# Hidden products in one fp32 form, modulation over four column groups, one gather plan for both layers

## The chip, the cores and the metric

The kernel runs on one core of one Trainium2 chip. The metric is the time of one execution on the device, in microseconds (us).

## The reference

One inference step of a backbone with two layers, D = 1024, on 128 context tokens and 512 latent tokens. Layer 0 mixes tokens by a gated linear recurrence in two directions, layer 1 by windowed attention; after each comes PEER, a retrieval over 128 x 128 experts of one neuron. Each sub-layer is modulated by six vectors that a linear map makes of the conditioning vectors.

```python
for i in range(DEPTH):
    mod_p = (cond_ctx @ ada_w[i] + ada_b[i]).reshape(1, N_MOD, 1, D_MODEL)
    mod_s = (cond_lat @ ada_w[i] + ada_b[i]).reshape(Bs, N_MOD, 1, D_MODEL)
...
def _peer(x, w_q, sub_keys, u, v):
    q = (x @ w_q).reshape(T, PEER_HEADS, 2, PEER_DQ_HALF)
    s = jnp.einsum('thpd,hpnd->thpn', q, sub_keys, preferred_element_type=jnp.float32)
    s1, i1 = lax.top_k(s[:, :, 0], PEER_TOPK)
    s2, i2 = lax.top_k(s[:, :, 1], PEER_TOPK)
...
    best, pos = lax.top_k(cand, PEER_TOPK)
    eidx = jnp.take_along_axis(cidx, pos, axis=-1)
    gate = jax.nn.softmax(best, axis=-1)
...
        hb = jax.nn.gelu(jnp.einsum('tkd,td->tk', u[ib], xb), approximate=False)
        return jnp.einsum('tk,tkd->td', gb * hb, v[ib])
```

## The kernel before

The program is a row of stages, each a block that all engines enter and leave together: recurrence (`rec_mixer`), output projection, PEER of layer 1, attention, output projection, PEER of layer 2. (The text counts the layers from 1.) PEER treats its 640 tokens in two ways. Two tiles of 128 tokens go by gather: GpSimd fetches the rows of u and v of each chosen expert (`Gather.issue`), VectorE takes dot products and weighted sums, two rows at a time (`Gather.pair`, lines 821 to 835), 128 pairs and one call more per layer. The other three tiles, 384 tokens (`TD`), go densely: the products of h with all 16384 rows of u, in 128 tiles of 128 experts, then GELU, then times a dense matrix of gates, then products with v.

PEER has four stages. `peer_scores` makes h and the scores. `peer_select` finds the best 16 of 256 candidates per head on VectorE; meanwhile TensorE makes the first 60 u tiles in layer 1, 72 in layer 2, and gather pairs run in the places that `pairs` gives, (2, 2, 3) per token tile in layer 1 and (2, 1, 3) in layer 2. `peer_gates` builds the gate matrix: VectorE makes one-hot vectors (lines 1223 to 1227) for eight tokens, a unit `n` of 48; TensorE multiplies them, two matmuls per token (lines 1245 and 1247), with a part of a u tile woven in behind each; ScalarE copies the result (line 1272) and stores it. In all 36 u tiles and 20 gather pairs run here. `peer_experts` makes the u tiles left over (`late`: 32 in layer 1, 20 in layer 2), loads the stored ones from `hidden`, multiplies by the gates on VectorE (line 1445, `gated`) and accumulates the output on TensorE (line 1369), six fp32 matmuls of 512 columns per tile.

A u tile is a product in three bf16 parts: `HiddenStream` loads it in fp32 into one of four slots `ust`, ScalarE copies the high half (`take_high`, line 888), VectorE subtracts for the low half (`take_low`, line 895), and TensorE does 8 x 3 matmuls of 384 columns (line 929). A slot is free again when its low half is taken:

```python
            if m >= self.RAW:
                sp.wait_ge(self.ul, m - self.RAW + 1)
```

`Modulation` makes the six modulation vectors in 48 pieces of 128 columns, in groups of four pieces. A piece is eight fp32 matmuls with the two conditioning vectors as weights (line 78), which add up in partitions 0 and 1 of PSUM. ScalarE copies a group's rows (line 99), TensorE turns them into columns (`turn`, line 88), and VectorE adds the bias at the end (line 104). Layer 1's first 16 pieces run at the kernel's start, behind the sums of squares of the first norm (line 144); its other 32 in the last head of the recurrence, between the head's levels; layer 2's 48 in layer 1's selection.

Of the kernel before, what the change touches and what calls it, by code (L numbers as in the profile page):

```python
# [8 lines left out]
P = 128  # L9
# [5 lines left out]
NMOD = 6  # L15
RH = 8
# [29 lines left out]
class Modulation:  # L46
# [4 lines left out]
    def __init__(self, nc, cst, ada_w, adab, modT, slots, row_ps, rows, col_ps, first, last, tag):  # L51
# [10 lines left out]
        self.loaded = self.made = 0  # L62

# [7 lines left out]
    def pe(self, pe):  # L71
# [23 lines left out]
    def act(self, act, g):  # L95
# [3 lines left out]
        self.nc.scalar.activation(self.rows[0:2, g % 2, :], self.row_ps[g % 2][0:2, :], ACT.Copy).then_inc(self.copied, 1)  # L99
# [114 lines left out]
def rec_mixer(nc, cst, modT, w_in_d, gn_in, masks_in, st_in, st_out, yT, ada_w, adab_in, consts):  # L214

    Q_, FF_, FB_, G_, V_ = range(5)
    with nc.cleanup_on_exit(), ExitStack() as ctx:
# [5 lines left out]
        rows = [sb(f"rec_rows{i}", [2, 2, BANK]) for i in range(2)]  # L223
# [27 lines left out]
        ones_set = sem("rec_ones_set")  # L251
        small_in = sem("rec_small_in")
# [391 lines left out]
def peer_scores(nc, cst, modT, wqk, h_hi, h_lo, hx, room, vals, idxs, eh, tag):  # L644
# [3 lines left out]
    with nc.cleanup_on_exit(), ExitStack() as ctx:  # L648
# [74 lines left out]
        def _(act):  # L723
# [4 lines left out]
            eh.take_high(act, eh.DEPTH)  # L728
# [19 lines left out]
        def _(dve):  # L748
# [4 lines left out]
            eh.take_low(dve, eh.DEPTH)  # L753
# [97 lines left out]
class HiddenStream:  # L851
# [5 lines left out]
    def __init__(self, nc, ctx, uT, h_hi, h_lo, hid, late, tag):  # L857
# [1169 lines left out]
```

## Time and profile before

| what | value |
|---|---|
| median of 3 runs | 4509.74 us |
| lowest, highest | 4503.81, 4512.46 us |
| profiled execution | 4501.2 us |
| its span | 4499.6 us |
| TensorE matmul busy | 4024.4 us (89%) |
| VectorE busy | 3047.2 us (68%) |
| ScalarE busy | 1009.9 us (22%) |
| mean granted TensorE clock | 0.954 |
| HBM traffic over the span | 245 GB/s |

PE is TensorE's matmuls, PEld its weight loads, DVE VectorE, ACT ScalarE, POOL GpSimd, SP the engine that issues most transfers. An fp32 matmul stands in the trace as two records. The records of matmuls overlap their successors, so that a rate is read from the distance of starts.

### The profile page before, as it was taken

Reading aid. Unit: us, or ns where it says so; the run is one execution under the profiler, and the core shown is the slowest. Engines: PE = TensorE matmul, PEld = TensorE weight load, DVE = VectorE, ACT = ScalarE, POOL = GpSimd, SP = SyncE. Lnnn points to the kernel's source line nnn. Section 1 sums busy time; section 2 is a strip of 40 time slices with the busy share of each in tenths; the row PEclk is TensorE's granted clock in tenths of the full one; section 3 lists DMA queues with packets and bytes.
Section 4 is the critical chain, followed back from the end, with each engine's and each line's share of the span. In section 5 each row is a group of like instructions: output and inputs, shape, how many; then the busy total and the mean of one; then the engine's idle time right before and its main releaser. Section 6 shows DMA issues by size and latency. Waiting matters only on the chain. (4 is left out here: it accounts for less than half of the span.)

```text
span 4499.6 us, 53630 instructions
## 1 busy us (share of the span) xinstructions
PE 4024.4 (89%) x18814; PEld 2311.2 (51%) x18814; DVE 3047.2 (68%) x6376; ACT 1009.9 (22%) x1597; POOL 703.9 (16%) x548
## 2 busy tenths in 40 slices
PE   7999989989987789999998877998887779989998
PEld 5667765556554445444444555554544445434443
DVE  1666634678889867766554675468898968756664
ACT  2111102123344411100002253213334541000000
POOL 0000000013221122322210000002221113322220
PEclk9999999999988899999998899999998889999999
DMA  4111231189978899999971000117887879999994
GB/s 148 49 47 47 71 133 66 42 323 377 373 293 319 315 364 370 379 389 390 393 293 51 24 1 33 65 42 290 321 304 296 324 300 399 410 374 406 403 404 187
DMA packets 294097, 1104.11 MB, mean 245 GB/s; under 512 B 30960, under 2 KB 133488, under 8 KB 224880
## 3 DMA queue, kind: packets, MB, share of 16 engines
q0 software_dynamic: 74752, 539.00, 30.1%
q1 hardware_dynamic: 142512, 312.35, 19.3%
q10 hardware_dynamic: 76608, 249.86, 14.5%
q8 instruction: 129, 2.11, 0.2%
q14 instruction: 96, 0.79, 0.0%
HBM read 1006.72 MB, written 94.37 MB: 245 GB/s over the span
## 5 line engine op out<-in xcount | busy, mean ns | idle before, releaser
L809 POOL DMA_INDIRECT room_p<-in_uv,ga_eidx_p x512 | 686.2, 1340 | 3103.1 <-DVEq L836 1944.6
L1369 PE MATMUL ex_psF_p<-ex_vst_p,ex_gh_p 128*128 128x512 f32 x1848 | 813.6, 596 | 14.7 <-DVE ex_gh_p L1445 8.6
L835 DVE SCALAR_TENSOR_TENSOR ga_acc_p<-room_p,ga_ge_p,ga_acc_p 128x1024 f32<-128x1024 f32 x504 | 625.0, 1281 | 21.1 <-issue 0.9
L821 DVE CUSTOM_DVE_ANT_0 room_p<-room_p,hx_p 128x1024 f32<-128x1024 f32 x512 | 605.5, 1218 | 14.5 <-DMA room_p<-in_uv,ga_eidx_p 10.9
L1369 PEld LDWEIGHTS ex_psF_p<-ex_vst_p,ex_gh_p 128*128 128x128 f32 x1848 | 351.4, 191 | 442.7 <-issue 431.0
L1369 PE MATMUL ex_psF_p<-eh_ust_p,ex_gh_p 128*128 128x512 f32 x1224 | 536.5, 597 | 14.5 <-DVE ex_gh_p L1445 14.5
L929 PE MATMUL sl_psH_p<-h_hi_p,eh_uhi_p 128*128 128x384 bf16 x1056 | 351.5, 333 | 82.1 <-DVE eh_ulo_p L895 57.2
L895 DVE TENSOR_TENSOR eh_ulo_p<-eh_ust_p,eh_uhi_p 128x1024 bf16<-128x1024 f32 x256 | 311.0, 1224 | 127.7 <-ACT eh_uhi_p L888 110.0
L1369 PEld LDWEIGHTS ex_psF_p<-eh_ust_p,ex_gh_p 128*128 128x128 f32 x1224 | 234.1, 192 | 311.7 <-issue 311.6
L929 PE MATMUL sl_psH_p<-h_lo_p,eh_uhi_p 128*128 128x384 bf16 x1056 | 350.9, 332 | 0.0
L929 PE MATMUL sl_psH_p<-h_hi_p,eh_ulo_p 128*128 128x384 bf16 x1056 | 350.6, 332 | 0.0
L847 ACT ACTIVATE ga_ge_p<-ga_h_p 128x2 f32<-128x2 f32 x256 | 50.9, 199 | 1266.2 <-PE ex_psF_p L1369 1127.3
L1245 PE MATMUL gt_ps_p<-gt_ohh_p,gt_oh_p 128*128 128x128 bf16 x768 | 184.8, 241 | 130.9 <-DVEq L1228 130.9
L693 PE MATMUL ps_psA_p<-room_p,ps_wst_p 128*128 128x128 f32 (+1 forms) x1024 | 286.4, 439 | 16.3 <-ACTq L137 16.3
L888 ACT ACTIVATE eh_uhi_p<-eh_ust_p 128x1024 bf16<-128x1024 f32 x256 | 269.7, 1055 | 130.8 <-issue 118.6
L366 PE MATMUL rec_psA<-rec_hT,rec_wst 128*128 128x128 f32 (+1 forms) x1024 | 291.2, 437 | 4.0 <-ACTq L137 3.2
L1272 ACT ACTIVATE gt_gs_p<-gt_ps_p 128x1024 f32<-128x1024 f32 x96 | 189.2, 1971 | 256.9 <-PE gt_ps_p L1247 256.9
L1445 DVE TENSOR_TENSOR ex_gh_p<-ex_est_p,ex_gst_p 128x384 f32<-128x384 f32 x204 | 111.4, 559 | 194.5 <-DMA ex_est_p<-hidden 98.3
L828 DVE TENSOR_TENSOR ga_ge_p<-ga_ge_p,ga_gsel_p 128x2 f32<-128x2 f32 x256 | 41.1, 161 | 296.1 <-ACT ga_ge_p L847 276.2
L929 PE MATMUL gt_psH_p<-h_hi_p,eh_uhi_p 128*128 128x384 bf16 x576 | 209.2, 363 | 20.2 <-ACT eh_ge_p L917 13.7
L693 PEld LDWEIGHTS ps_psA_p<-room_p,ps_wst_p 128*128 128x128 f32 x1024 | 154.7, 194 | 127.9 <-issue 124.9
L929 PE MATMUL gt_psH_p<-h_lo_p,eh_uhi_p 128*128 128x384 bf16 x576 | 208.9, 363 | 0.0
(247 smaller groups left out, 5620.8 us busy)
## 6 DMA issues: line engine op xcount, KB each, us to landing
eh_ust_p<-in_uT SPq DMA_DIRECT2D x256, 512.0 KB, 8.1
ex_vst_p<-in_uv ACTq DMA_DIRECT2D x154, 512.0 KB, 8.5
eh_ust_p<-in_uv ACTq DMA_DIRECT2D x102, 512.0 KB, 8.5
gates<-gt_gs_p ACTq DMA_DIRECT2D x24, 2048.0 KB, 7.8
ex_gst_p<-gates SPq DMA_DIRECT2D x128, 384.0 KB, 15.1
hidden<-eh_ge_p ACTq DMA_DIRECT2D x204, 192.0 KB, 6.1
ex_est_p<-hidden SPq DMA_DIRECT2D x204, 192.0 KB, 14.5
rec_wst<-in_ada_w SPq DMA_DIRECT2D x48, 512.0 KB, 4.2
```

Of the source, the lines that this page charges most:

```text
L366: last = nc.tensor.matmul(out, lhs, rhs, start=(k == 0), stop=(k == KD - 1))
L693: last = nc.tensor.matmul(psA[s % 2][:, col], wst[s][:, k, :], hT[:, k, tok], start=(k == 0), stop=(k == KD - 1))
L809: self.nc.gpsimd.indirect_dma_start(self.slot[s % self.RING], None, self.uv, bass.IndirectOffsetOnAxis(self.eidx[:, s:s + 1], 0)).then_inc ...
L821: nc.vector.tensor_tensor_reduce(out=row, in0=row, in1=self.hx[:, s // W, :], scale=1.0, scalar=0.0, op0=ALU.mult, op1=ALU.add, accum_out= ...
L835: nc.vector.scalar_tensor_tensor(acc[:], row, self.gw[:, s:s + 1], acc[:], op0=ALU.mult, op1=ALU.add)
L888: self.nc.scalar.activation(self.u_hi[m % self.DEPTH][:], self.ust[m % self.RAW][:], ACT.Copy).then_inc(self.uh, 1)
L895: self.nc.vector.tensor_tensor(self.u_lo[m % self.DEPTH][:], self.ust[m % self.RAW][:], self.u_hi[m % self.DEPTH][:], ALU.subtract).then_i ...
L929: return nc.tensor.matmul(ps, a[:, m // 3, :], b[:, m // 3, :], start=(m == 0), stop=(m == 3 * KD - 1))
L1245: nc.tensor.matmul(o, oh2[n % 3][:, x // 2, :, x % 2], ohh[n % 3][:, x // 2, :, x % 2], start=True, stop=False)
L1272: nc.scalar.activation(gs[b % 2][:, :, TI * q:TI * q + TI].rearrange("p j t -> p t j"), ps[n % 3][:], ACT.Copy).then_inc(ev, 1)
L1369: last = nc.tensor.matmul(psF[:, t, x, :], gh[n % 3][:, P * t:P * t + P], vbuf[vslot[n]][:, BANK * x:BANK * x + BANK], start=(n == 0), sto ...
L1445: nc.vector.tensor_tensor(gh[n % 3][:].rearrange("p (b t) -> p b t", t=TB), src[:].rearrange("p (b t) -> p b t", t=TB), gst[n // J % 2][:, ...
```

## The change

1. u tiles of the selection and gate stages are multiplied in fp32 straight from `ust`: eight matmuls of 384 columns with `h_all`, an fp32 copy of h made once per layer in `eh_spare`. No halves are made there, and a slot is free when the product is done (`hp`). The late tiles keep three bf16 parts; their halves lie in `eh_spare` too, so the first of them is made when the last early product is done, in the expert stage.
2. In the gate stage a u matmul follows every third gate matmul instead of a smaller one following each.
3. In a modulation piece the matmuls for k = 0 to 7 write to partitions 0, 32, 64, 96 in turn. ScalarE copies four strips per group, and `turn` multiplies with `pick`, which adds the four up. At the start eight pieces run ahead of the sums of squares, and TensorE waits for `picked`.
4. Layer 2 takes `tiles` = 60 and `pairs` = (2, 2, 3) as layer 1.

The diff, cut to its core:

```diff
@@ Modulation
+    def clear(self, dve):
+        for g in range(2):
+            self.nc.vector.memset(self.rows[:, g, :], 0.0)
+        dve.drain().then_inc(self.cleared, 1)
...
         for k in range(KD):
-            last = self.nc.tensor.matmul(self.row_ps[g % 2][0:2, P * j:P * j + P], self.cst.cond[:, k, :],
-                                         self.slots[n % depth][:, k, :], start=(k == 0), stop=(k == KD - 1))
+            q = COLS * (k % (P // COLS))
+            last = self.nc.tensor.matmul(self.row_ps[g % 2][q:q + 2, P * j:P * j + P], self.cst.cond[:, k, :],
+                                         self.slots[n % depth][:, k, :], start=(k < P // COLS), stop=(k >= KD - P // COLS))
...
-            last = self.nc.tensor.matmul(self.col_ps[:, self.GROUP * g + j, :], self.rows[0:2, g % 2, P * j:P * j + P],
-                                         self.cst.ident[0:2, 0:2], start=True, stop=True)
+            last = self.nc.tensor.matmul(self.col_ps[:, self.GROUP * g + j, :], self.rows[:, g % 2, P * j:P * j + P],
+                                         self.cst.pick[:], start=True, stop=True)
...
-        self.nc.scalar.activation(self.rows[0:2, g % 2, :], self.row_ps[g % 2][0:2, :], ACT.Copy).then_inc(self.copied, 1)
+        for q in range(0, P, COLS):
+            last = self.nc.scalar.activation(self.rows[q:q + 2, g % 2, :], self.row_ps[g % 2][q:q + 2, :], ACT.Copy)
+        last.then_inc(self.copied, 1)
@@ rec_mixer
-            pe.wait_ge(const_in, 64)
+            pe.wait_ge(picked, 1)
             pe.wait_ge(ones_set, 1)
-            norm.pe(pe)
             pe.wait_ge(sil, 1)
             for n in range(split):
+                if n == split // 2:
+                    norm.pe(pe)
                 early.pe(pe)
@@ peer_scores
-            eh.take_high(act, eh.DEPTH)
+            nc.scalar.activation(eh.h_all, hT[:, :, 0:TD], ACT.Copy)
...
-            eh.take_low(dve, eh.DEPTH)
@@ HiddenStream
         for m in range(self.loads, min(upto, NK)):
-            if m >= self.RAW:
-                sp.wait_ge(self.ul, m - self.RAW + 1)
+            n = m - self.RAW
+            if n >= self.early:
+                sp.wait_ge(self.ul, n - self.early + 1)
+            elif n >= 0:
+                sp.wait_ge(self.hp, n + 1)
...
+            self.landed(act, m)
+            act.wait_ge(self.hp, max(self.early, m - self.DEPTH + 1))
+            self.nc.scalar.activation(self.u_hi[n % self.DEPTH], self.ust[m % self.RAW][:], ACT.Copy).then_inc(self.uh, 1)
...
+    def pe_part(self, pe, m, k):
+        if k == 0:
+            self.landed(pe, m)
             if m >= 2:
                 pe.wait_ge(self.hg, m - 1)
-        last = hidden_product(self.nc, self.psH[m % 2][:, 0:TD], self.u_hi[m % self.DEPTH], self.u_lo[m % self.DEPTH],
-                              self.h_hi, self.h_lo, i)
-        if i == 3 * KD - 1:
+        last = self.nc.tensor.matmul(self.psH[m % 2][:, 0:TD], self.ust[m % self.RAW][:, k, :], self.h_all[:, k, :],
+                                     start=(k == 0), stop=(k == KD - 1))
+        if k == KD - 1:
             last.then_inc(self.hp, 1)
@@ peer_select
-                eh.take_high(act, m + eh.DEPTH)
...
+            if mod:
+                mod.clear(dve)
...
-            def spent(us):
-                clock[0] += us
-                while eh.lows < tiles and eh.lows * span <= clock[0] * tiles:
-                    eh.take_low(dve, eh.lows + 1)
@@ peer_gates
-                eh.take_low(dve, woven + (2 * TI * (n + 2) - 1) // PARTS + 1)
...
+            def part(pe, i):
+                if i % 3 == 0:
+                    eh.pe_part(pe, woven + i // PARTS, i % PARTS // 3)
@@ peer_experts
             for n in range(2):
                 v(n)
+            eh.take_high(act, eh.DEPTH)
             gelu(0)
...
         def _(dve):
+            eh.take_low(dve, eh.DEPTH)
             for n in range(NK):
@@ peer
-    tiles, pairs = (60, (2, 2, 3)) if ada else (72, (2, 1, 3))
+    tiles, pairs = 60, (2, 2, 3)
```

How the order of instructions moves, at three places. First TensorE at the very start of the program (L144, after the change L157, are the sums of squares; L78, then L87, the modulation matmuls; L88, then L97, the turns). Before:

```order
L144 MATMUL rec_psA<-yT,ones 128x128
L144 MATMUL rec_psA<-yT,ones 128x512
L78 MATMUL rec_psB<-rec_wst,cond 2x128 x48
L88 MATMUL rec_psB<-ident,rec_rows 128x2 x4
L78 MATMUL rec_psB<-rec_wst,cond 2x128 x32
L88 MATMUL rec_psB<-ident,rec_rows 128x2 x4
```

After:

```order
L87 MATMUL rec_psB<-rec_wst,cond 2x128 x48
L97 MATMUL rec_psB<-pick,rec_rows 128x2 x4
L87 MATMUL rec_psB<-rec_wst,cond 2x128 x16
L157 MATMUL rec_psA<-yT,ones 128x128
L157 MATMUL rec_psA<-yT,ones 128x512
```

Six pieces, a turn and two pieces now stand ahead of the sums of squares, which were first.

Second, TensorE in the gate stage, where the units begin (L929, then L933, is the u product; L1245 and L1247, then L1247 and L1249, the gate matmuls). Before:

```order
L1245 MATMUL gt_ps_p<-gt_ohh_p,gt_oh_p 128x128
L929 MATMUL gt_psH_p<-h_hi_p,eh_uhi_p 128x384
L1247 MATMUL gt_ps_p<-gt_ohl_p,gt_oh_p 128x128
L929 MATMUL gt_psH_p<-h_lo_p,eh_uhi_p 128x384
L1245 MATMUL gt_ps_p<-gt_ohh_p,gt_oh_p 128x128
L929 MATMUL gt_psH_p<-h_hi_p,eh_ulo_p 128x384
```

After:

```order
L1247 MATMUL gt_ps_p<-gt_ohh_p,gt_oh_p 128x128
L933 MATMUL gt_psH_p<-eh_spare_p,eh_ust_p 128x384
L1249 MATMUL gt_ps_p<-gt_ohl_p,gt_oh_p 128x128
L1247 MATMUL gt_ps_p<-gt_ohh_p,gt_oh_p 128x128
L1249 MATMUL gt_ps_p<-gt_ohl_p,gt_oh_p 128x128
L933 MATMUL gt_psH_p<-eh_spare_p,eh_ust_p 128x384
```

Each gate matmul had a bf16 u matmul behind it; now one fp32 u matmul stands behind every third.

Third, VectorE in the same stage, from the third unit on (L1223 to L1227 make the one-hots; L821 to L835, then L839 to L853, are a gather pair). Before:

```order
L1227 TENSOR_TENSOR gt_ohl_p<-gt_ohl_p,pk_p 128x1024
L895 TENSOR_TENSOR eh_ulo_p<-eh_ust_p,eh_uhi_p 128x1024
L821 ISA room_p,ga_h_p<-room_p,hx_p 128x1024
L821 ISA ga_h_p 128x1
L821 ISA room_p,ga_h_p<-room_p,hx_p 128x1024
L821 ISA ga_h_p 128x1
L828 TENSOR_TENSOR ga_ge_p<-ga_ge_p,ga_gsel_p 128x2
L835 SCALAR_TENSOR_TENSOR ga_acc_p<-room_p,ga_ge_p,ga_acc_p 128x1024 x2
```

After:

```order
L1227 TENSOR_TENSOR gt_ohl_p<-gt_ohl_p,pk_p 128x1024
L839 ISA room_p,ga_h_p<-room_p,hx_p 128x1024
L839 ISA ga_h_p 128x1
L839 ISA room_p,ga_h_p<-room_p,hx_p 128x1024
L839 ISA ga_h_p 128x1
L846 TENSOR_TENSOR ga_ge_p<-ga_ge_p,ga_gsel_p 128x2
L853 SCALAR_TENSOR_TENSOR ga_acc_p<-room_p,ga_ge_p,ga_acc_p 128x1024 x2
```

The subtraction that stood between one-hots and pair is gone; the rest keeps its order.

## Rows read from the trace of the kernel before

**Rows 1.** Busy time by stage: stretch, length, each engine's busy us (instructions), clock, DMA.
```profile
545.00:640.70 95.70, 83.76 (x714) 65.63 (x713) 48.35 (x95) 8.03 (x12) 2.16 (x4) 0.96 0.49 165
907.70:1273.90 366.20, 347.06 (x2313) 211.88 (x2313) 306.26 (x685) 118.23 (x179) 100.54 (x62) 0.98 0.94 364
1273.90:1586.40 312.50, 229.04 (x1632) 145.67 (x1633) 265.97 (x369) 147.10 (x140) 47.57 (x40) 0.83 0.79 301
1586.40:2383.00 796.60, 789.15 (x2304) 367.33 (x2305) 505.71 (x723) 59.16 (x141) 187.54 (x154) 0.99 0.93 361
3046.00:3388.90 342.90, 296.94 (x1737) 171.32 (x1738) 299.25 (x668) 130.24 (x187) 89.02 (x54) 0.97 0.83 316
3388.90:3698.90 310.00, 223.81 (x1633) 143.22 (x1634) 265.90 (x369) 147.07 (x140) 47.95 (x40) 0.85 0.80 303
3698.90:4477.00 778.10, 751.55 (x2019) 342.33 (x2020) 509.10 (x739) 42.49 (x122) 213.55 (x162) 0.98 0.96 375
```

**Rows 2.** Waits of PE in layer 1's gate stage: us in total, times, longest.
```profile
PE gt_ps_p L1245 <- DVEq L1228: 63.9, 27, 5.3
```

**Rows 3.** Waits of PE in layer 2's selection.
```profile
PE sl_psH_p L929 <- DVE eh_ulo_p L895: 41.5, 25, 3.0
```

**Rows 4.** Waits of DVE in the last head, 545 to 636 us.
```profile
DVE rec_acc L567 <- PE rec_psB L375: 18.0, 6, 4.9
DVE rec_rs L630 <- PE rec_psB L438: 11.9, 2, 7.9
DVE rec_sto L609 <- PE rec_psB L419: 6.0, 1, 6.0
```

**Rows 5.** The chain that ended last: start us, us, what.
```profile
3716.93 5.15 PE ex_psF_p L1369 x12
3722.08 3.90 PE ex_psH_p L929 x24
```

**Rows 6.** VectorE's groups in layer 1's gate stage: busy us, mean ns, idle before.
```profile
L895 DVE TENSOR_TENSOR eh_ulo_p<-eh_ust_p,eh_uhi_p 128x1024 bf16<-128x1024 f32 x36 | 44.1, 1226 | 31.7 <-ACT eh_uhi_p L888 28.3
```

**Rows 7.** ScalarE's groups in layer 1's selection.
```profile
L888 ACT ACTIVATE eh_uhi_p<-eh_ust_p 128x1024 bf16<-128x1024 f32 x60 | 63.4, 1057 | 54.7 <-issue 50.3 <-PE sl_mod_ps_p L78 2.4 <-DMA eh_ust_p<-in_uT 1.0
L99 ACT ACTIVATE sl_rows_p<-sl_mod_ps_p 2x512 f32<-2x512 f32 x12 | 6.8, 570 | 0.0
```

**Rows 8.** Waits of PE in layer 1's selection: us in total, times, longest.
```profile
PE sl_psH_p L929 <- DVE eh_ulo_p L895: 15.7, 10, 5.8
```

**Rows 9.** PE in layer 1's selection in order of time, one modulation piece.
```profile
923.95 1.91 PE L78 MATMUL sl_mod_ps_p<-sl_wst_p,cond 128*2 128x128 f32 x16
925.79 0.34 PE L929 MATMUL sl_psH_p<-h_hi_p,eh_uhi_p 128*128 128x384 bf16 x1
```

**Rows 10.** The kernel's first 62 us in order of time.
```profile
17.81 10.96 PE L144 MATMUL rec_psA<-yT,ones 128*128 128x128 f32 x32 [17.81 <-DMA iota<-in_iota]
...
39.27 1.05 PE L88 MATMUL rec_psB<-ident,rec_rows 2*128 2x2 f32 x8
...
40.25 7.15 PE L78 MATMUL rec_psB<-rec_wst,cond 128*2 128x128 f32 x64
...
61.78 0.19 DVE L104 TENSOR_TENSOR modT<-rec_psB,rec_adab 128x32 f32<-128x32 f32 x1 [27.80 <-PE rec_psB L88]
```

**Rows 11.** Last one-hot product of each unit, layer 1: ns min/median/max, first and last start.
```profile
L1227 DVE TENSOR_TENSOR gt_ohl_p<-gt_ohl_p,pk_p x48: 681/684/685, 1276.2 to 1555.0; 128x1024 bf16<-128x1024 bf16 x48
```

**Rows 12.** PE in layer 1's gate stage in order of time: start us, us.
```profile
1439.61 0.29 PE L1245 MATMUL gt_ps_p<-gt_ohh_p,gt_oh_p 128*128 128x128 bf16 x1 [5.28 <-DVEq L1228]
...
1440.43 0.31 PE L1245 MATMUL gt_ps_p<-gt_ohh_p,gt_oh_p 128*128 128x128 bf16 x1
...
1446.34 0.22 PE L1245 MATMUL gt_ps_p<-gt_ohh_p,gt_oh_p 128*128 128x128 bf16 x1
...
1446.56 0.22 PE L1247 MATMUL gt_ps_p<-gt_ohl_p,gt_oh_p 128*128 128x128 bf16 x1
```

**Rows 13.** Transfers of the u tiles, L880, from issue to landing.
```profile
DMA to landing us min/median/max: 3.1/8.1/36.2
```

More of the change, by code:

```diff
@@ L15 @@
 NMOD = 6
+COLS = 32
 RH = 8
@@ L222, in rec_mixer @@
         adab = sb("rec_adab", [P, NMOD * KD, 2])
-        rows = [sb(f"rec_rows{i}", [2, 2, BANK]) for i in range(2)]
+        rows = [sb(f"rec_rows{i}", [P, 2, BANK]) for i in range(2)]
         wst = sb("rec_wst", [P, 5, KD, P])
@@ L251, in rec_mixer @@
         ones_set = sem("rec_ones_set")
+        picked = sem("rec_picked")
         small_in = sem("rec_small_in")
@@ L509, in _ @@
             nc.vector.memset(cst.ones[:], 1.0)
+            early.clear(dve)
+            later.clear(dve)
             dve.drain().then_inc(ones_set, 1)
             dve.wait_ge(const_in, 64)
+            nc.vector.tensor_reduce(cst.pick[:], cst.ident[:].rearrange("p (j c) -> p c j", c=COLS)[:, 0:2, :], AX, ALU.add)
+            dve.drain().then_inc(picked, 1)
             dve.wait_ge(adab_sem, 16)
@@ L861, in __init__ @@
         self.order = list(range(late, NK)) + list(range(late))
-        self.early = NK - late
+        self.late, self.early = late, NK - late
         self.loads = self.highs = self.lows = 0
         self.ust = [sb(f"eh_ust{s}", [P, KD, P]) for s in range(self.RAW)]
-        self.u_hi = [sb(f"eh_uhi{s}", [P, KD, P], BF16) for s in range(self.DEPTH)]
-        self.u_lo = [sb(f"eh_ulo{s}", [P, KD, P], BF16) for s in range(self.DEPTH)]
+        self.h_all = spare[:].rearrange("p (k t) -> p k t", t=TD)
+        halves = spare[:].bitcast(BF16).rearrange("p (s k e) -> p s k e", k=KD, e=P)
+        self.u_hi = [halves[:, s] for s in range(self.DEPTH)]
+        self.u_lo = [halves[:, self.DEPTH + s] for s in range(self.DEPTH)]
         self.ge = [sb(f"eh_ge{s}", [P, TD]) for s in range(2)]
@@ L899, in pe @@
-    def pe(self, pe, m):
-        for i in range(3 * KD):
-            self.pe_part(pe, m, i)
-    def pe_part(self, pe, m, i):
-        if i == 0:
-            pe.wait_ge(self.ul, m + 1)
+        for n in range(self.highs, min(upto, self.late)):
+            m = self.early + n
+            self.landed(act, m)
+            act.wait_ge(self.hp, max(self.early, m - self.DEPTH + 1))
+            self.nc.scalar.activation(self.u_hi[n % self.DEPTH], self.ust[m % self.RAW][:], ACT.Copy).then_inc(self.uh, 1)
+            self.highs = n + 1
@@ new lines, in take_low @@
+    def take_low(self, dve, upto):
+        for n in range(self.lows, min(upto, self.late)):
+            dve.wait_ge(self.uh, n + 1)
+            self.nc.vector.tensor_tensor(self.u_lo[n % self.DEPTH], self.ust[(self.early + n) % self.RAW][:],
+                                         self.u_hi[n % self.DEPTH], ALU.subtract).then_inc(self.ul, 1)
+            self.lows = n + 1
+    def pe(self, pe, m):
+        for k in range(KD):
+            self.pe_part(pe, m, k)
+    def pe_part(self, pe, m, k):
+        if k == 0:
+            self.landed(pe, m)
@@ L923, in finish @@
             act.wait_ge(self.sv[s], 16 * ((self.early - s + 1) // 2))
-def hidden_product(nc, ps, hi, lo, h_hi, h_lo, m):
-    a, b = ((hi, h_hi), (hi, h_lo), (lo, h_hi))[m % 3]
-    return nc.tensor.matmul(ps, a[:, m // 3, :], b[:, m // 3, :], start=(m == 0), stop=(m == 3 * KD - 1))
 def hidden_products(nc, ps, hi, lo, h_hi, h_lo):
     for m in range(3 * KD):
-        last = hidden_product(nc, ps, hi, lo, h_hi, h_lo, m)
+        a, b = ((hi, h_hi), (hi, h_lo), (lo, h_hi))[m % 3]
+        last = nc.tensor.matmul(ps, a[:, m // 3, :], b[:, m // 3, :], start=(m == 0), stop=(m == 3 * KD - 1))
     return last
```

57 lines of the change are left out of this document (16 added, 41 removed).

## The prediction

> **What bounds the kernel now.** I read the busy time by stage first [rows 1]. TensorE is busy for 751 of 778 us in the second expert stage, 789 of 797 us in the first, 347 of 366 us in the first selection. In these stages a matmul added or removed moves the end. Three stages are different. In both gate stages (312.5 and 310.0 us) TensorE is busy for only 229 and 224 us and VectorE for 266, with TensorE's granted clock at 0.83 and 0.85: there the list of waits says that TensorE waits for VectorE's one-hots, 63.9 us in 27 waits [rows 2]. In layer 2's selection TensorE waits 41.5 us for the low halves that VectorE makes [rows 3]. The last head of the recurrence (545 to 641 us) has TensorE at 83.8 us and VectorE at 48.4 us, and VectorE's longest waits are for TensorE [rows 4]. So the same edit, which takes work from VectorE and gives work to TensorE, must be costed with opposite signs by stage.
>
> **The product of a u tile.** Today a tile is 24 bf16 matmuls of 384 columns and takes 3.90 us; six fp32 matmuls of 512 columns take 5.15 us [rows 5]. Eight fp32 matmuls of 384 columns stream the same 6 x 512 = 3072 columns, so a tile will take 5.15 us, 1.25 us more. In return a tile costs VectorE one subtraction less (1.226 us, [rows 6]) and ScalarE one copy less (1.06 us, [rows 7]).
>
> **Layer 1's selection, 60 tiles.** +60 x 1.25 = +75.0 us. The waits for the low half go: -15.7 us [rows 8]. The modulation is the next term. Nothing else comes near: VectorE is left with 306 - 60 x 1.23 = 232 us, and the DMA moves 364 GB/s now and would move less per us.
>
> **Modulation.** A piece is eight fp32 matmuls, 16 records, and costs TensorE 925.79 - 923.95 = 1.84 us [rows 9]. The change puts successive k into the column groups 0, 32, 64 and 96. What overlap this gives no row of this kernel shows, so it is bounded: 1.84 us (none) and 0.46 us (four at once). I take the middle way from how the records lie: each fp32 matmul is two records on the same columns of the array, and they follow each other. Issued in order, the second of k must wait for the first of k, so only it and the first of k+1 can run together: eight steps instead of 16, 0.97 us per piece with the last record, so -0.87 us. In selection: 48 x 0.87 = -41.8 us. ScalarE now makes four copies of 0.57 us per group of pieces instead of one [rows 7], 2.3 us, while a group takes TensorE four to five tiles: hidden. Sum for layer 1's selection: 75.0 - 15.7 - 41.8 = **+17.5 us**.
>
> TensorEngine Tiling (Array Packing), section Theoretical Speedup, in the Trainium skill promises up to four times for a stationary side of 32 or fewer columns. By that rule a piece would be 0.46 us and selection alone 24 us shorter than in my sum. No row of before can confirm it; it is rival B.
>
> **Start of the kernel.** TensorE begins at 17.81 us with the sums of squares (10.9 us, in part at half clock), runs 16 pieces and four turns, and VectorE has the modulation at 61.78 us [rows 10]. Afterwards TensorE waits for `picked` (one small reduction behind the same DMA, under 1 us later), and half the pieces go ahead of the sums. 16 x 0.87 = -14 us. Against this: each turn comes two pieces after its group, 1.9 us, while four copies take 2.3 us, and the last turn has nothing ahead of it: +4 us with the later start. **-10 us**, bounds 0 and -20 (pieces 5 to 15 must still arrive: five slots).
>
> **Last head.** 32 pieces x 0.87 = 28 us of TensorE's time go. VectorE's waits for TensorE there are 18.0 us for the level tiles, 11.9 for the last sums, 6.0 for the states, and less for two other steps [rows 4]; some remain because every level must go VectorE, TensorE, VectorE. I take **-22 us**, bounds 0 and -32.
>
> **Gate stages, one per layer.** VectorE's last product for a unit first starts at 1276.2 and for the 48th unit at 1555.0: 5.93 us a unit, 285 us for 48 [rows 11]. Per layer 32 of the 36 subtractions lie in them, 1.226 us each in records that overlap a little: -37 us of VectorE, and about 4 us of its 28.3 us of waits for ScalarE [rows 6]; the rest of these waits stand at the stage's end, behind stores that stay. VectorE then needs 285 - 41 = 244 us, 5.1 us a unit. Can TensorE follow? Now a gate matmul and a u matmul take 0.22 us together (1446.34 to 1446.56), which leaves 0.06 us for the gate matmul [rows 12]. A unit afterwards is 5.33 fp32 matmuls (3.43 us) and 16 gate matmuls, ten of them back to back. Lower bound 16 x 0.06: 4.4 us. Upper bound by the nearest row with a full set of weights for few columns, eight records in 0.98 us, 0.12 each [rows 10]: 5.4 us. I stand near the lower end, 4.6 us, since its row has the operand type and the shape of these very matmuls. TensorE is then almost as full as VectorE, and units with a gather pair are long on VectorE (three buffers smooth this only in part): I give back 5 us. **-36 us each, -72 us.** Low end of the gain 0, high end 41 each.
>
> **Expert stages.** The first late tiles' halves are no longer made ahead, since their buffers hold h. TensorE's first product waits for one copy (1.06 us), one subtraction (1.23 us) and the hand-overs: **+2.7 us** in layer 1 and again in layer 2. The gates' transfer into the first product of the output is due later and stays covered.
>
> **Layer 2 takes tiles = 60.** Selection: 72 tiles x 3.90 = 280.8 us become 60 x 5.15 = 309.0 us, and 41.5 us of waits go: **-13.3 us**. Twelve tiles move into its expert stage, whose plan is then layer 1's, and that stage lasts 796.6 us where layer 2's lasts 778.1 [rows 1]: +18.5, with the start **+21.2 us**. That is less than 12 x 3.90 = 46.8, because layer 2 now spends about 25 us waiting for stored tiles.
>
> **Sum.** -10 - 22 + 17.5 - 72 + 2.7 - 13.3 + 21.2 = -75.9 us. The profiled execution took 4501.2 us, so 4425.3; the median of the runs is 8.5 us above it, so **4434 us**, -1.7%. Changes within 0.2% (9 us) can't be told from none.
>
> **Rivals.**
> - A, as above: 0.50, own range 4410 to 4458.
> - B, all four column groups run together (0.46 us a piece): selection another -24, start and last head -5 together, since arrivals and VectorE end these next. 4405 us. The separate columns speak for it, the pairs of records against it. 0.17.
> - C, the groups don't run together. Selection +41.8, start +10, last head +22: 4434 + 74 = 4508 us, no measurable change. For it: today's records of a piece are spaced evenly at 1.84 / 16 = 0.115 us, as streaming alone would give, and whether two such streams can be fed at once no row shows. 0.12.
> - D, TensorE bounds the gate stages. After a wait of 5.28 us today two pairs take 0.82 us (1439.61 to 1440.43), 0.41 each against 0.22, the lower of the clock's two levels [rows 12]; at that rate a unit would be about 9 us. If the clock keeps its mean of 0.83 (a third of the time at half), 48 units take about as long as now and both -36 are gone: 4506. Halfway: 4470. Against it: the long waits come from units with a pair, and they shrink from 5 to about 1 us when TensorE's unit grows from 3.5 to 4.6. 0.14.
> - E, the slower side: u slots. A slot is now free only when the product is done, not when the halves are taken, so a load has three tiles to land: 3 x 5.15 = 15.5 us in layer 2's selection. Today the median landing is 8.1 us, the longest 36.2 [rows 13]. With landings of L a tile takes L / 3: the balance of -76 is used up over the 120 selection tiles at 0.63 us a tile, so at L = 17.4 us; at 19 us the kernel takes 4434 + 140 = 4574. The median and a lighter DMA in layer 2's selection (316 GB/s) speak against it. 0.07.
>
> **Range and chances.** A, B, most of D and nearly all of C lie in 4395 to 4508. Faster by over 0.2%: A, B and most of D, 0.78. Same: C and the end of D, 0.12. Slower: E, and C or D with something on top, 0.10.
>
> **What the profile after should show.** Tiles of L933 spaced at 5.15 us in both selections, with no waits of TensorE for u. Pieces of L87 at about 0.97 us: 0.5 means B, 1.84 means C. The first selection about 384 us, layer 2's about 330, the gate stages about 276, expert stages near 800 both, with TensorE's clock in the gate stages above 0.9 (near 0.83 with units of 6 us means D). The modulation at about 52 us instead of 61.78. Waits of TensorE for `eh_ust` of several us per tile would be E. I would be most wrong if the gate stages don't shrink.

## The result, and the profile after

The changed kernel takes **4384.35 us** (median of 4 runs, 4378.52 to 4390.22) against 4506.77 us for the kernel before on the same chip: ratio 0.9729, 95% interval 0.9712 to 0.9746. The prediction said 4434 us with a range from 4395 to 4508. The direction was right, the gain was 122 us instead of 76, and the time lies 11 us below the range. The profiled execution has a span of 4377.0 us.

Below are the windows of the changed kernel by stage, in the columns of [rows 1]: the last head, then selection, gates and experts of layer 1, then of layer 2.

```profile
536.00:610.00 74.00, 50.97 (x720) 40.05 (x720) 48.41 (x95) 22.30 (x36) 2.16 (x4) 0.85 0.65 232
872.70:1238.60 365.90, 361.38 (x1833) 207.54 (x1833) 239.69 (x628) 80.44 (x155) 74.60 (x62) 0.99 0.94 362
1238.60:1514.70 276.10, 253.73 (x1344) 147.06 (x1344) 226.11 (x335) 115.17 (x107) 46.94 (x40) 0.96 0.91 346
1514.70:2309.40 794.70, 786.97 (x2303) 366.77 (x2304) 506.77 (x724) 59.71 (x142) 187.66 (x154) 1.00 0.94 361
2971.80:3287.00 315.20, 313.19 (x969) 184.53 (x969) 238.50 (x624) 52.23 (x107) 75.62 (x62) 0.99 0.89 337
3287.00:3561.20 274.20, 251.70 (x1344) 146.27 (x1344) 226.17 (x335) 115.14 (x107) 47.35 (x40) 0.97 0.92 351
3561.20:4353.60 792.40, 788.93 (x2303) 367.76 (x2304) 506.81 (x724) 59.58 (x142) 188.22 (x154) 0.99 0.94 362
```

Set beside [rows 1], and with the modulation at 51.3 us instead of 61.8 and at 600.2 instead of 634.6 in the last head:

| term | predicted | measured |
|---|---|---|
| start | -10 | -10.5 |
| last head | -22 | -24 |
| layer 1 selection | +17.5 | -0.3 |
| layer 1 gates | -36 | -36.4 |
| layer 1 experts | +2.7 | -1.9 |
| layer 2 selection | -13.3 | -27.7 |
| layer 2 gates | -36 | -35.8 |
| layer 2 experts | +21.2 | +14.3 |

Two rows miss by 18 and 14 us, two more by 5 and 7. A stage is counted from its first product to the first product of the next, and the rows of the gates and experts must be read with that in mind: the section on why the prediction was right or wrong takes them apart. In both selections TensorE is now busy nearly all the time (361 of 366 us, 313 of 315), so what a u tile and a piece cost there can be read off directly. TensorE in layer 1's selection, in order of time (start us, us, what):

```profile
885.53 0.62 PE L87 MATMUL sl_mod_ps_p<-sl_wst_p,cond 128*2 128x128 f32 x16
886.08 5.43 PE L933 MATMUL sl_psH_p<-eh_spare_p,eh_ust_p 128*128 128x384 f32 x16
891.43 0.62 PE L87 MATMUL sl_mod_ps_p<-sl_wst_p,cond 128*2 128x128 f32 x16
```

From start to start a piece is 886.08 - 885.53 = 0.55 us where the kernel before had 1.84 [rows 9]; 0.97 was predicted. A tile with the step into the next piece is 891.43 - 886.08 = 5.35 us; from one record of a tile to the next it is 0.322 us, so a tile by itself is 16 x 0.322 = 5.15. The waits that the change was to remove are gone: the list of TensorE's waits in the gate stage now begins with

```profile
PE gt_ps_p L1247 <- DVEq L1228: 7.2, 5, 2.0
PE gt_psH_p L933 <- ACT eh_ge_p L942: 4.4, 6, 1.8
```

against 63.9 us in [rows 2], and there is no wait for the low half in either selection [rows 3, 8].

### The profile page after: what moved, and what is told of

It is laid out like the page before. It is cut to its first block and busy times, and to the rows that moved or that the text cites. A ratio compares the mean times of both kernels' runs of the same rounds, so it can differ in the third digit from the quotient of the medians.

```text
span 4377.0 us, 50040 instructions
## 1 busy us (share of the span) xinstructions
PE 4093.4 (94%) x17278; PEld 2310.6 (53%) x17278; DVE 2834.8 (65%) x6191; ACT 868.7 (20%) x1479; POOL 638.1 (15%) x548
## 5 line engine op out<-in xcount | busy, mean ns | idle before, releaser
L827 POOL DMA_INDIRECT room_p<-in_uv,ga_eidx_p x512 | 620.4, 1212 | 3068.6 <-DVEq L854 1921.5
L933 PE MATMUL sl_psH_p<-eh_spare_p,eh_ust_p 128*128 128x384 f32 x1920 | 638.6, 492 | 23.5 <-PEq L667 23.2
L853 DVE SCALAR_TENSOR_TENSOR ga_acc_p<-room_p,ga_ge_p,ga_acc_p 128x1024 f32<-128x1024 f32 x504 | 625.2, 1282 | 21.5 <-issue 1.3
L839 DVE CUSTOM_DVE_ANT_0 room_p<-room_p,hx_p 128x1024 f32<-128x1024 f32 x512 | 605.9, 1220 | 33.5 <-DMA room_p<-in_uv,ga_eidx_p 18.8
L933 PEld LDWEIGHTS sl_psH_p<-eh_spare_p,eh_ust_p 128*128 128x128 f32 x1920 | 364.0, 192 | 275.1 <-issue 37.6
L933 PE MATMUL gt_psH_p<-eh_spare_p,eh_ust_p 128*128 128x384 f32 x1152 | 494.5, 520 | 12.5 <-ACT eh_ge_p L942 9.0
L1368 PE MATMUL ex_psF_p<-eh_ust_p,ex_gh_p 128*128 128x512 f32 x1152 | 499.6, 592 | 0.0
L955 PE MATMUL ex_psH_p<-h_hi_p,eh_spare_p 128*128 128x384 bf16 x1024 | 263.3, 330 | 21.6 <-DVE eh_spare_p L920 21.6
L381 PEld LDWEIGHTS rec_psA<-rec_hT,rec_wst 128*128 128x128 f32 x1024 | 150.8, 193 | 97.2 <-issue 92.3
L933 PEld LDWEIGHTS gt_psH_p<-eh_spare_p,eh_ust_p 128*128 128x128 f32 x1152 | 181.6, 194 | 34.0 <-issue 18.7
L920 DVE TENSOR_TENSOR eh_spare_p<-eh_ust_p,eh_spare_p 128x1024 bf16<-128x1024 f32 x64 | 78.0, 1224 | 146.6 <-ACT eh_spare_p L914 146.6
L955 PE MATMUL ex_psH_p<-h_lo_p,eh_spare_p 128*128 128x384 bf16 x512 | 169.2, 331 | 0.0
```

The source lines that it names most:

```text
L381: last = nc.tensor.matmul(out, lhs, rhs, start=(k == 0), stop=(k == KD - 1))
L827: self.nc.gpsimd.indirect_dma_start(self.slot[s % self.RING], None, self.uv, bass.IndirectOffsetOnAxis(self.eidx[:, s:s + 1], 0)).then_inc ...
L839: nc.vector.tensor_tensor_reduce(out=row, in0=row, in1=self.hx[:, s // W, :], scale=1.0, scalar=0.0, op0=ALU.mult, op1=ALU.add, accum_out= ...
L853: nc.vector.scalar_tensor_tensor(acc[:], row, self.gw[:, s:s + 1], acc[:], op0=ALU.mult, op1=ALU.add)
L920: self.nc.vector.tensor_tensor(self.u_lo[n % self.DEPTH], self.ust[(self.early + n) % self.RAW][:], self.u_hi[n % self.DEPTH], ALU.subtrac ...
L933: last = self.nc.tensor.matmul(self.psH[m % 2][:, 0:TD], self.ust[m % self.RAW][:, k, :], self.h_all[:, k, :], start=(k == 0), stop=(k == ...
```

## The experiments

Twelve kernels ran, each beside the kernel before. Stage lengths are from first product to first product of the next stage, in each one's profiled execution; the experts' end with the first matmul that brings in the sums of the gather.

### One and two column groups

```diff
-            q = COLS * (k % (P // COLS))
+            q = 0        # one group; the other run has COLS = 64
```

(Not shown: with one group the start and stop flags go back to the first and last k, and one strip is copied instead of four.)

> The changed kernel with all eight matmuls of a modulation piece back in the first column group (one copy of a rows tile instead of four; order at the start, fp32 products and plan stay). Theory T, four groups run together: in the changed kernel a piece adds 0.64 us between two u tiles, before it added 1.93, so 48 pieces cost +62 us in the first selection, the last head gets its 24 us back and the start about 12: near 4384 + 98 = 4482 us. Theory P, the prediction's pairs: the pieces saved 0.87 each and the rest of the gain came from the clock, so +42, +22, +10 = +74, near 4458 us.

> The changed kernel with two column groups (0 and 64) instead of four. Theory T: what runs together is set by the number of groups, so a piece is 8 steps of 0.109 us instead of 4, +0.43 us: 48 x 0.43 = +21 in the first selection, about +5 in the last head and +5 at the start, near 4415 us, and the records of one piece start in twos. Theory P: only neighbours in the order can overlap, so two groups do as well as four and the time stays at 4384 within 9 us.

Measured: one group 4474.27 us (ratio to before 0.9908, 0.9879 to 0.9937), two groups 4392.51 us (0.973, 0.9712 to 0.9749). The same place in the two traces, one group first, then two:

```profile
923.09 1.91 PE L87 MATMUL sl_mod_ps_p<-sl_wst_p,cond 128*2 128x128 f32 x16
924.92 5.43 PE L933 MATMUL sl_psH_p<-eh_spare_p,eh_ust_p 128*128 128x384 f32 x16
```

```profile
888.95 1.04 PE L87 MATMUL sl_mod_ps_p<-sl_wst_p,cond 128*2 128x128 f32 x16
889.92 5.43 PE L933 MATMUL sl_psH_p<-eh_spare_p,eh_ust_p 128*128 128x384 f32 x16
```

Start to start a piece takes 1.83, 0.97 and 0.55 us with one, two and four groups: 16, 8 and 4 steps of 0.109 us. In the traces the starts of a piece's 16 records come one by one, in twos 7 ns apart, and in fours 7 ns apart. So the spacing shows theory T, and theory P falls: P had predicted 0.97 for four groups, and that is what two groups give. The time of the whole kernel would not have told: two groups came out 22 us under theory T's 4415 and within P's 9 us of 4384, and against the kernel before, two and four groups have the same ratio (0.973 and 0.9729, each with about 0.0018 to either side). Their medians lie 8 us apart, the profiled executions 15.

By stage, one group costs layer 1's selection 56.4 us (422.4 against 366.0), the last head 26.7 and the start 11.4. Two groups cost 15.3, 4.0 and nothing (21, 5 and 5 were expected). The second halving, 0.42 us in each of 32 pieces, brings only 4 us in the head, where VectorE's waits for TensorE are nearly used up already. At the start TensorE never waits for a weight with two groups; with four it does, so that the arrivals take back what the shorter pieces give.

### The three parts alone

The first run has the kernel before with the modulation and the start alone, the second with the fp32 products alone, the third with the plan alone:

```diff
-    tiles, pairs = (60, (2, 2, 3)) if ada else (72, (2, 1, 3))
+    tiles, pairs = 60, (2, 2, 3)
```

> The kernel before with the modulation in four column groups and the new order at the start; products in halves and layer 2's plan as before. Theory T: start -10, last head -24, first selection: TensorE is freed of 62 us, but VectorE has 306 us of work there and becomes the bound, so -45 to -55; together near 4507 - 84 = 4423 us. If the modulation only gave the 0.87 us per piece of the prediction: -10, -22, -42, 4433 us. The pieces' spacing in the trace decides between them, not the time.

> The kernel before with the fp32 products in selections and gates alone; modulation in one column group and layer 2's plan of 72 tiles as before. By the prediction's prices: +59 in the first selection (75.0 - 15.7), -36 twice, +2.7 twice, layer 2's selection 72 x 1.25 - 41.5 = +48.5: +41, near 4548 us. Theory W, a wait for a low half costs more than its length because the clock falls to its lower level after it (20.7 us at the lower level in layer 2's selection before, 4.8 after) and stages hand over better: first selection +55, gates -72, layer 2's selection +34, experts -2 twice: +13, near 4520 us.

> The kernel before with layer 2's plan alone changed (60 tiles and pairs 2, 2, 3 in both layers). Theory D, the plan gives by itself what the prediction wrote for it: 12 tiles of 3.90 us go from a selection where TensorE is the fuller engine (-47, less some waits), +18.5 in layer 2's experts: -20, near 4487 us. Theory V, with halves VectorE bounds such a selection (the run with the modulation alone had 300 us of TensorE, 307 of VectorE and still took 363): four more pairs for VectorE make layer 2's selection 355 to 360 us instead of 343, experts +15 to +18: +30, near 4537 us.

> The changed kernel with layer 2's plan of before (72 tiles, pairs 2, 1, 3). TensorE bounds the selection now, so 12 tiles x 5.15 = +62 there, -15 in layer 2's experts: +47, near 4431 us. If instead the plan gave little, within 9 us of 4384.

The edit shown is that of the third; the first two take the other parts of the change as they stand in its diff. The fourth goes the other way: the changed kernel with this one line as it was.

| kernel | us | ratio (95%) | L1 sel. | gates | L2 sel. | L2 exp. |
|---|---|---|---|---|---|---|
| before | 4507 | 1 | 366 | 312, 310 | 343 | 778 |
| modulation alone | 4472 | 0.9909 (0.9891 to 0.9926) | 363 | 310, 310 | 348 | 792 |
| products alone | 4516 | 1.0017 (1.0005 to 1.0029) | 424 | 273, 268 | 377 | 780 |
| plan alone | 4517 | 1.003 (1.0018 to 1.0041) | 366 | 312, 313 | 342 | 797 |
| products and modulation | 4428 | 0.9835 (0.981 to 0.986) | 363 | 273, 271 | 377 | 777 |
| all | 4384 | 0.9729 (0.9712 to 0.9746) | 366 | 276, 274 | 315 | 793 |

Alone, the parts give -34, +9 and +12 us by the medians, which adds up to -13 (by the ratios -41, +8 and +14, or -20); together they give -122. The expectation for the modulation alone (4423 to 4433 us by either theory) missed by 40 to 50 us: the start and the last head gave their 35, the selection 3 instead of 42 or more. The selections explain it. The same windows as in [rows 1], with the modulation alone (layer 1's selection), with products alone (both selections), and with the plan alone (layer 2's):

```profile
872.60:1235.80 363.20, 300.42 (x2313) 170.38 (x2314) 307.29 (x687) 139.54 (x215) 100.48 (x62) 0.93 0.93 366
```

```profile
909.80:1334.10 424.30, 422.72 (x1833) 253.18 (x1834) 238.96 (x626) 58.80 (x119) 76.24 (x62) 0.99 0.85 313
3067.20:3444.40 377.20, 375.23 (x1161) 220.83 (x1161) 218.65 (x597) 57.35 (x115) 64.35 (x54) 0.99 0.80 285
```

```profile
3046.60:3388.80 342.20, 262.56 (x1450) 145.56 (x1451) 305.93 (x684) 112.27 (x167) 100.50 (x62) 0.93 0.82 314
```

With halves, 47 us less of TensorE (300 against 347) make the stage only 3 us shorter, since TensorE now has to wait for the low halves of a VectorE with 307 us of work. What TensorE no longer does turns into waits:

```profile
PE sl_psH_p L948 <- DVE eh_ulo_p L914: 60.4, 29, 6.7
```

That is 60.4 us of waits where [rows 8] had 15.7, and the clock falls from 0.98 to 0.93. With fp32 products TensorE is the bound (423 of 424 us), and then every matmul saved counts. The plan is the same story: alone it takes 34 us of TensorE out of layer 2's selection (297 to 263) and gains nothing there, since VectorE has 306 us of work; with fp32 products it gains 61 us (377 to 315) and costs the experts 16. Layer 2's selection and experts in the changed kernel with the plan of before, to be set against the fifth and seventh row of the changed kernel above:

```profile
2962.90:3339.50 376.60, 374.55 (x1161) 220.62 (x1162) 218.55 (x597) 57.41 (x115) 64.05 (x54) 1.00 0.80 286
3610.60:4387.60 777.00, 751.37 (x2017) 341.75 (x2018) 510.63 (x740) 42.87 (x122) 218.44 (x162) 0.98 0.96 375
```

Both selections are full of TensorE's work, but in the experts 26 us are free with this plan and 4 with the other: the tiles that move there fill time in which TensorE would have waited. Theory D for the plan falls; theory V had the right sign and was too dark by 20 us, since 306 us of VectorE still fitted into 342. Of the run with products alone, theory W (4520) came near and the prediction's own prices (4548) did not: layer 2's selection gave 377.2, where 342.9 + 48.5 = 391 was priced, and the two gate stages became 81 us shorter, where 72 was priced.

### VectorE loaded again in the gate stages

```diff
                 dve.drain().then_inc(oh, 1)
+                while extra < 32 * (n + 1) // NU:
+                    nc.vector.tensor_reduce(spent[:], eh.h_all[:, 0:3, :], AX, ALU.add)
+                    extra += 1
```

> The changed kernel with 32 extra instructions on VectorE in each gate stage, one for every subtraction that went (a sum over 128 x 1152 fp32, result unused). Theory V, VectorE's time per unit sets the gate stage when it holds the subtraction: the stage goes back from 275 to about 305 us, +60 to +70 in all, near 4450 us, and TensorE's time at the lower clock rises from 19 towards 100 us a stage. Theory P, TensorE's own unit with fp32 products is the bound and the fall of 36 came from its clock and from fewer instructions: at most +15 a stage, under 4415 us.

Measured: 4442.86 us (0.9867, 0.9844 to 0.989), +59. Layer 1's gate stage:

```profile
1237.70:1545.70 308.00, 263.46 (x1345) 151.06 (x1345) 266.17 (x367) 114.03 (x107) 47.34 (x40) 0.93 0.82 310
```

VectorE is back at the 266 us of [rows 1] and the stage at 308 us (307 in layer 2), though TensorE's work is that of the changed kernel. So 32 and 33 of the 36 us that each gate stage gained are VectorE's freed time. The clock is 0.93, not the 0.83 of before, and the stage is nearly as long: the lower clock is not what made it long. The second half of theory V, time at the lower clock rising to 100 us, did not happen (41 us).

### The order at the start

```diff
-                if n == split // 2:
-                    norm.pe(pe)
+            norm.pe(pe)          # ahead of all pieces
```

> The changed kernel with the sums of squares ahead of all pieces again, as before. The run with one column group had the new order and wrote the modulation at 62.9 us where the kernel before wrote it at 62.0. Theory O, the order gave nothing and the columns all of the 10.5 us: 51 to 53 us for the modulation, total within 3 us of 4384. Theory P, the prediction's picture in which arrivals and TensorE both matter: pieces that wait for their transfer behind the sums make it 55 to 60.

Measured 4385.96 us (0.9743, 0.9727 to 0.9759); the modulation comes at 54.7 us instead of 51.3, between the two theories and nearer to P. So the new order gives 3 us at the start when the pieces are short, and with one column group it gave nothing (62.8 us against 61.8 before); the columns give the rest. On the whole kernel 3 us can't be told from none. TensorE in the first 55 us, order of before first, then the changed kernel:

```profile
18.04 11.73 PE L157 MATMUL rec_psA<-yT,ones 128*128 128x128 f32 x32 [18.04 <-DVEq L529]
29.71 2.37 PE L87 MATMUL rec_psB<-rec_wst,cond 128*2 128x128 f32 x80
34.18 0.62 PE L87 MATMUL rec_psB<-rec_wst,cond 128*2 128x128 f32 x16 [2.11 <-DMA rec_wst<-in_ada_w]
...
52.77 1.87 PE L97 MATMUL rec_psB<-pick,rec_rows 128*128 128x2 f32 x8 [2.51 <-ACT rec_rows L111]
```

```profile
18.25 3.53 PE L87 MATMUL rec_psB<-rec_wst,cond 128*2 128x128 f32 x80 [18.25 <-DVEq L530]
22.98 0.62 PE L87 MATMUL rec_psB<-rec_wst,cond 128*2 128x128 f32 x16 [1.20 <-DMA rec_wst<-in_ada_w]
...
27.60 10.54 PE L157 MATMUL rec_psA<-yT,ones 128*128 128x128 f32 x32
...
49.42 1.87 PE L97 MATMUL rec_psB<-pick,rec_rows 128*128 128x2 f32 x8 [2.50 <-ACT rec_rows L111]
```

In both the five pieces that have arrived run at once, and the next ones wait for their transfers (DMA in the brackets). With the pieces first, these transfers run under the sums of squares: it pays to free the first five slots early. The 2.5 us ahead of the last turn, the four copies of its rows, were in the forecast.

### Looking for a better balance

In the changed kernel the selections are bound by TensorE, with VectorE busy 240 of 366 and 239 of 315 us. So some tiles can go back to halves, 1.25 us cheaper for TensorE, 1.2 dearer for VectorE:

```diff
+        eh.halve(sb, tiles, lambda m: m % 3 == 1)   # these tiles in bf16 halves
```

(Not shown: the methods that make these halves and place the subtractions among VectorE's work. The second run takes `m % 2 == 1` in layer 2, with two pairs of buffers for the halves instead of one.)

> The changed kernel with every third u tile of both selections (20 of 60) again in bf16 halves, through one pair of buffers. Theory T: TensorE bounds both selections and VectorE has room (240 + 25 us of work in 366; 239 + 25 in 315), so 20 x 1.25 = -25 us each, near 4334 us. Theory S, any product that needs a low half ties TensorE to VectorE's order of work (69 us of such waits with the modulation alone): waits take back most of it, 4375 to 4395 us.

> The run with every third tile in halves, and in layer 2's selection every second one (30 of 60) with two pairs of buffers; layer 1 the same. Theory T: TensorE still sets layer 2's selection (291 us of work in 302), 10 x 1.25 = -12 us, near 4339 us. Theory V: with 273 us of work and 45 us of waits VectorE is the bound by now, and the time stays at 4351 within 9 us.

Every third tile: **4351.21 us** (0.9656, 0.9633 to 0.9679), the fastest of all, 33 us under the changed kernel. Every second one in layer 2: 4362.21 us (0.9683, 0.9667 to 0.9699), 11 slower again, so that neither of its two theories gave the number. The intervals of the two ratios just touch, but the stage that differs is 11 us longer too. Every third tile, layer 1's and layer 2's selection, then every second in layer 2:

```profile
877.70:1231.90 354.20, 338.31 (x1994) 195.08 (x1994) 262.90 (x648) 99.71 (x175) 76.22 (x62) 0.97 0.95 370
2966.60:3268.70 302.10, 290.56 (x1129) 170.54 (x1129) 261.24 (x645) 71.32 (x127) 83.85 (x62) 0.99 0.89 349
```

```profile
2963.00:3276.00 313.00, 285.14 (x1209) 165.22 (x1209) 272.96 (x655) 81.38 (x137) 87.58 (x62) 0.96 0.87 335
```

-12 and -13 us instead of the -25 each of theory T. TensorE's work did fall by 23 us in each, but 11 and 10 us of that came back as idle time. TensorE's longest waits inside the two stages are, in layer 1 for weights of the modulation and in layer 2 for the rows that VectorE has selected:

```profile
PE sl_mod_ps_p L87 <- DMA sl_wst_p<-in_ada_w: 6.6, 2, 4.3
PE sl_ps_p L1106 <- DVEq L1209: 7.6, 2, 4.3
```

In layer 1 the transfers are busy 0.95 of the time (370 GB/s), and ScalarE, which issues the stores of the tiles and also the loads of the modulation's weights, waits for the stores:

```profile
ACT eh_ge_p L975 <- DMA hidden<-eh_ge_p: 124.5, 30, 8.1
```

It was 31.7 us in the changed kernel. That these waits make the weights late is likely, but no run isolates it. In layer 2, with every second tile in halves, both kinds of waits for VectorE grow, and the clock falls to 0.96:

```profile
PE sl_ps_p L1107 <- DVEq L1210: 13.5, 3, 5.7
PE sl_psH_p L989 <- DVE sl_ulo_p L918: 12.3, 8, 4.0
```

The other way is to give layer 2's selection fewer tiles:

```diff
-    tiles, pairs = 60, (2, 2, 3)
+    tiles, pairs = 60 if ada else 52, (2, 2, 3)
```

> The changed kernel with 52 tiles instead of 60 in layer 2's selection. The 8 tiles cost 5.15 us each in the selection and 3.90 as late ones: -41 there until VectorE (239 us of work and 45 of waits) ends it at about 284, and +31 in the experts, where TensorE is busy for 789 of 792 us: 4374 to 4384 us. If the experts' transfers (DMA share 0.94 there) bound that stage, whose late tiles load 512 KB where a stored one loads 196, it costs +38: 4384 to 4392 us.

> The changed kernel with both findings, one in each layer: in layer 1's selection every third of the 60 tiles in bf16 halves (354 us instead of 366, where the core's transfers are next: ScalarE waited 124 us for stores there), in layer 2 no halves and 52 tiles (-8 net of the two stages by the profiles, -17 by the medians). If they add, 4384 - 12 - 8 to 17 = 4355 to 4364 us, no better than the run with every third tile halved in both layers (4351). If layer 2's gain is the whole 17 and layer 1's share of the other run was more than its stage shows, 4340 to 4350.

4367.33 us (0.9699, 0.9683 to 0.9715), 17 less than the changed kernel: selection 275.4 us, experts 824.7.

```profile
2971.10:3246.50 275.40, 272.37 (x841) 159.93 (x841) 238.57 (x624) 48.28 (x99) 74.80 (x62) 0.99 0.92 363
3517.40:4342.10 824.70, 820.40 (x2497) 386.39 (x2498) 517.20 (x732) 71.35 (x158) 177.78 (x154) 0.99 0.92 351
```

TensorE fills both, so the tiles pass from one stage to the other at their prices. That is -39.8 and +32, -8 by the profiled stages. The selection went below the 284 us at which VectorE was expected to end it: VectorE's waits for ScalarE there fell from 45.1 to 2.6 us. The time is 7 us below the expected range; the profiled executions differ by 12 us and the medians by 17, and what lies beyond the 8 is not placed. The second theory, transfers as the bound of the experts, is out: +32 there, not +38. Both together: 4358.88 us (0.9662, 0.9644 to 0.9679), inside what adding foretold and no better than every third tile alone.

## Why the prediction was right or wrong

**Right.** The tile of fp32 products at 5.15 us (+1.25 each): 60 and 72 such tiles fill the selections. The gate stages, -36 each, with VectorE as their bound before and TensorE just under it after (the run with VectorE loaded again gives 32 of the 36 us back). In the changed kernel VectorE's last product for a unit starts at 1240.9 for the first unit and at 1481.1 for the 48th, 5.11 us a unit, where 5.1 was forecast; and a u matmul with its three gate matmuls takes 1247.40 - 1246.53 = 0.87 us, so TensorE's unit is 16/3 x 0.87 = 4.64 us, where 4.6 was forecast:

```profile
L1227 DVE TENSOR_TENSOR gt_ohl_p<-gt_ohl_p,pk_p x48: 681/684/687, 1240.9 to 1481.1; 128x1024 bf16<-128x1024 bf16 x48
1246.53 0.86 PE L933 MATMUL gt_psH_p<-eh_spare_p,eh_ust_p 128*128 128x384 f32 x2
1247.40 0.86 PE L933 MATMUL gt_psH_p<-eh_spare_p,eh_ust_p 128*128 128x384 f32 x2
```

The layer 2 plan's cost to the experts: 18.5 predicted, 16 and 20 in the two runs that isolate it. The start (-10) was right, and the last head (-22, measured -24) by luck in part: two errors met there, since pieces are cheaper than priced, and VectorE and the arrivals keep the difference. Rival C (no overlap), D (gates bound by TensorE) and E (u slots late) are out: the groups overlap; a unit of the gate stage is not 9 us; and TensorE's longest waits in the selections name no transfer of a u tile.

**Wrong, the step on the modulation: "only it and the first of k+1 can run together".** I concluded from two records on the same columns that the order forbids more than two at once, and so 0.97 us a piece. Records of four matmuls start within 21 ns of each other, then the next four: 0.55 us, 4 steps of 0.109. (The trace doesn't say which record belongs to which k.) That was rival B, given 0.17. The Trainium skill, TensorEngine Tiling (Array Packing), section Theoretical Speedup, promised up to four times there; the trace agrees, 16 steps became 4. The missing 0.42 us x 48 = 20 us covers the whole miss of 17.8 in layer 1's selection; B had put it at 24. (The run with two groups, whose pieces are the 0.97 us that were priced, gives 15 of it back.) In the last head the cheaper pieces brought only 4 us more than those of 0.97, since VectorE's waits for TensorE there are almost used up: 6.7, 3.3 and 3.2 us for the steps that had 11.9, 18.0 and 6.0 in [rows 4], and 3.5 for one more:

```profile
DVE rec_rs L649 <- PE rec_psB L453: 6.7, 2, 4.0
DVE rec_oT L641 <- PE rec_psB L446: 3.5, 1, 3.5
DVE rec_acc L586 <- PE rec_psB L390: 3.3, 3, 2.1
DVE rec_sto L628 <- PE rec_psB L434: 3.2, 1, 3.2
```

**Wrong, the step on layer 2's selection: "and 41.5 us of waits go".** I took the waits away at their length and the tiles at theirs, but [rows 1] shows that TensorE was busy 296.9 us with tiles worth 72 x 3.90 = 280.8: 16.1 us too much. After, it is 313.2 for 60 x 5.15 = 309.0: 4.2. These 12 us, and 2.5 us of small gaps, are the missing 14. They can be placed record by record. TensorE's clock was at the lower of its two levels for 20.7 us of that stage before and for 4.8 us after, and the records that ran then took 10.1 us more than their usual step before (0.163 us) and 2.4 us more after (0.322 us). Another 4.5 us of before lie in the records next to the waits, about 0.17 us at each. The products-alone run shows the same: 377.2 us, again 14 under the price, with 375.2 busy for tiles worth 370.8. So a wait costs its length, a little at its edges, and then the slower matmuls behind it.

**Right in size, booked in another stage: the start of the experts.** The +2.7 us that I charged for each start is there, as 3.4 us: the block of the stage begins at 1511.30 us, then come the first copy and subtraction, and the first product starts at 1514.71. Before, the first product followed the block's begin at once:

```profile
1511.30 0.94 ACTq L1415 DMA_DIRECT2D ex_vst_p<-in_uv  x2
1512.34 2.95 ACT L914 ACTIVATE eh_spare_p<-eh_ust_p 128x1024 bf16<-128x1024 f32 x3 [3.96 <-issue]
1513.43 3.50 DVE L920 TENSOR_TENSOR eh_spare_p<-eh_ust_p,eh_spare_p 128x1024 bf16<-128x1024 f32 x3 [26.31 <-ACT eh_spare_p L914]
1514.71 0.50 PE L955 MATMUL ex_psH_p<-h_hi_p,eh_spare_p 128*128 128x384 bf16 x1 [10.66 <-DVE eh_spare_p L920]
```

```profile
1586.37 0.94 ACTq L1416 DMA_DIRECT2D ex_vst_p<-in_uv  x2
1586.41 0.48 PE L929 MATMUL ex_psH_p<-h_hi_p,eh_uhi_p 128*128 128x384 bf16 x1 [12.12 <-PEq L1191]
```

But a stage counted from its first product gives these 3.4 us to the gates, whose -36.4 and -35.8 would be -39.8 and -39.2 without them: of the 5 us that the prediction gave back there for uneven units, only 1 to 2 were lost. And what the prediction left out, a wait for a low half that each expert stage had behind its second tile, is gone:

```profile
PE ex_psH_p L929 <- DVE eh_ulo_p L895: 1.7, 1, 1.7
PE ex_psH_p L929 <- DVE eh_ulo_p L895: 3.0, 1, 3.0
```

With 2.7 us moved and 1.7 and 3.0 us of waits gone, the two rows of the experts miss by 0.2 and 1.2 us instead of 4.6 and 6.9. So close a match is in part luck, since a single profiled execution can differ by more: layer 2's experts took 778 us before and 792 with the modulation alone, where nothing in that stage differs, and 10 of these 14 us are longer waits for products with gates (30.9 against 20.8 us).

The range was too narrow because its low end came from rival B alone (4405) less ten; both errors pointed the same way, and I had no case in which B and a cheaper second selection met (4434 - 29 - 14 = 4391).

## What to carry to other kernels

Price an edit by the engine that bounds its stage, and price the parts of a change together: an edit that frees TensorE is worth nothing while VectorE is the bound (-3 us in the selection) and its full price once another edit has freed VectorE (-58). In layer 2's selection TensorE's busy time exceeded count times duration by 16 us, and 12 of them left with the waits: look for such an excess before pricing a wait at its length. Where two forms of a product load different engines, one form everywhere need not be best: here a third of the tiles in the other form gained 33 us more.

## What the runs showed of the hardware

Matmuls with two output rows, placed in column groups 0, 32, 64 and 96 and issued one after another, ran four at a time even though each fp32 matmul is two records: 16 records took 1.83, 0.97 and 0.55 us in one, two and four groups. Going over from the tiles to such a piece and back costs the same with one group, two or four: the step from the last u record to the first of the piece is 0.415 us (0.322 us from one u record to the next) and the one behind the piece 0.20 us.

With VectorE loaded to 266 us the gate stage takes 308 us at a granted clock of 0.93, and [rows 1] has 312 us at 0.83: in this stage, where TensorE is not the bound, its lower clock went with its waits (31.0 and 63.9 us for the one-hots) and cost little. In layer 2's selection, where TensorE is nearly the bound, 20.7 us at the lower clock cost 10.1 us.
